# A later order of weight loads and of one product in the attention stage, and four scalings moved to GpSimd

**Trace summary.** How to read it: one execution, slowest core, us unless ns; L and a number is a source line. 1 busy time by engine, 2 the same in 40 slices (tenths; PEclk the granted TensorE clock), 3 DMA queues, 4 the chain that set the end, 5 groups by cost and what they waited for, 6 DMA issues and landing times.

```text
span 1508.1 us, 26676 instructions; the slowest of 8 cores (1495.5 to 1508.1 us)
## 1 busy us (share of the span) xinstructions
PE 1407.2 (93%) x8968; PEld 763.2 (51%) x9079; DVE 829.4 (55%) x1601; ACT 596.7 (40%) x1317; POOL 277.8 (18%) x339
## 2 busy tenths in 40 slices
PE   5999979899789989989999989999999999999996
PEld 3445645566555544445555545554454454454443
DVE  2224437677754565554434336546656656656776
ACT  4555335566345556664222224431121121121564
POOL 2111214254213345442000001100000000000111
PEclk9999999999789999999999999999999999999999
DMA  9542262331652125006321044659999999980112
GB/s 217 142 98 93 92 132 44 70 70 38 130 117 67 45 69 115 25 25 153 70 51 29 1 103 134 105 94 167 157 158 168 176 167 151 176 162 16 71 70 85
DMA packets 51532, 152.72 MB, mean 101 GB/s; under 512 B 5692, under 2 KB 27161, under 8 KB 46280
## 3 DMA queue, kind: packets, MB, share of 16 engines
q0 software_dynamic: 8352, 43.52, 19.4%
q10 hardware_dynamic: 1540, 44.00, 14.7%
q1 hardware_dynamic: 41508, 63.49, 14.4%
HBM read 173.67 MB, written 64.81 MB: 158 GB/s over the span
## 4 chain that ended last, share of the span: by engine, by line
PE 83%; DVE 4%; DMA 4%; issue 4%; ACT 3%; POOL 1%; SPq 1%; DVEq 0%; ACTq 0%; POOLq 0%
PE psum L286 74%; DMA xu<-x 2%; DMA smk<-ks 1%; PE psum L708 1%; PE psum L651 1%; DMA xr<-x 1%; ACT x2T L1330 1%; PE psum L677 1%; PE psum L849 1%; DMA kp<-kvst 1%; PE psum L742 1%; PE psum L293 1%; PE psum L782 1%; ACT jk L1320 1%; PE psum L824 0%
## 5 line engine op out<-in xcount | busy, mean ns | idle before, releaser
L286 PE MATMUL psum<-h2T,wm 128*128 128x411 bf16 (+1 forms) x1280 | 224.3, 337 | 1.1 <-ACT h2T L1286 1.1
L286 PE MATMUL psum<-wm,rT 128*128 128x512 bf16 x996 | 222.9, 381 | 1.5
L1309 ACT ACTIVATE rl<-psum 128x411 f32<-128x411 f32 (+1 forms) x160 | 81.9, 512 | 309.9 <-PE psum L286 309.8
L1719 DVE TENSOR_TENSOR xb<-psum,xb 128x512 f32<-128x512 f32 x256 | 175.0, 690 | 40.8 <-DVE xb L1719 27.1
L286 PE MATMUL psum<-wr,hT 128*128 128x512 bf16 x738 | 179.3, 389 | 3.3 <-issue 1.3
L286 PEld LDWEIGHTS psum<-h2T,wm 128*128 128x128 bf16 x1280 | 123.9, 97 | 99.7 <-issue 2.5
L1728 DVE TENSOR_TENSOR rT<-psum,rl 128x411 bf16<-128x411 f32 (+1 forms) x160 | 93.7, 586 | 125.6 <-ACT rl L1309 125.6
L286 PEld LDWEIGHTS psum<-wm,rT 128*128 128x128 bf16 x1024 | 99.8, 98 | 117.4 <-issue 1.6
L286 PE MATMUL psum<-hT,wqk 128*128 128x512 bf16 x610 | 148.8, 385 | 3.4 <-ACT q1T L1119 1.6
L286 PE MATMUL psum<-hT,t1w 128*128 128x411 bf16 (+1 forms) x640 | 119.1, 339 | 0.0
L286 PEld LDWEIGHTS psum<-wr,hT 128*128 128x128 bf16 x768 | 72.8, 101 | 79.6 <-issue 8.7
(11 more groups left out here) (234 smaller groups left out, 1991.5 us busy)
## 6 DMA issues: line engine op xcount, KB each, us to landing
ks<-ck ACTq DMA_DIRECT2D x16, 1023.5 KB, 38.7
vs<-cv ACTq DMA_DIRECT2D x16, 1023.5 KB, 30.0
wm<-w_up POOLq DMA_DIRECT2D x8, 1024.0 KB, 45.2
wm<-w_dn POOLq DMA_DIRECT2D x8, 1024.0 KB, 35.1
y<-xb SPq DMA_DIRECT2D x16, 512.0 KB, 2.6
kt<-rk SPq DMA_DIRECT2D x17, 432.0 KB, 3.5
xr<-x SPq DMA_DIRECT2D x14, 512.0 KB, 3.9
wr<-w_ret POOLq DMA_DIRECT2D x6, 1024.0 KB, 11.1
```

Source lines behind the costliest of these rows:

```text
L286: ins = T.matmul(out, lhsT=l, rhs=r, start=(i == 0), stop=(i == n - 1))
L1309: A.activation(out=rl[nu % 4][:, 0:w], in_=ps[:, nu % 4, 0:w], func=AF.Relu).then_inc(*act_up("rl", j, fi, bi))
L1719: V.tensor_tensor(out=xv, in0=ps[0:rows, bank_of["dn", j, t, hf], :], in1=xv, op=ALU.add).then_inc(*dve_dn("dadd", j, t, hf))
```

**Starting point.**

| | us |
|---|---|
| median of 3 runs | 1507.59 (1504.69 to 1509.12) |
| the profiled execution | 1509.13 |
| its span, slowest core (core 6) | 1508.1 |
| spans of cores 0 to 7 | 1501.0, 1498.6, 1499.7, 1495.5, 1495.6, 1499.7, 1508.1, 1504.2 |
| PE busy, share of the span | 1407.2 (93%) |
| DVE, ACT, POOL busy | 829.4, 596.7, 277.8 |

**Task.**

```
# per head group g: (window, dilation) = (128,1), (512,4), (2048,16); 4 heads each, 128 wide; nk = window // dilation = 128
s   = q . k * E**-0.5 + bias                  # a band of nk keys in each strided stream
m   = max(s); p = exp(s - m); den = sum(p)
o_g = p @ v / den;  lse_g = m + log(den)
alpha   = softmax over g of lse_g
att_out = sum over g of alpha_g * o_g         # merged over the three groups

# sample rows: the same for one query against the cached rows
# then: retention, gates and projections, MLP, per-layer embedding, final norm
```

**Patch.** Seven edits, all in the order of work; the arithmetic stays. The weight load of head 2 waits for `ex` of head 0, not for a projection; that of head 3 goes from step 35 to step 39, the first retention load from 54 to 59. The last of the 12 products goes from step 78 to 82 and its sum from 79 to 88, and with it the first load of the sample's value rows from 79 to 89. The first early retention product goes from step 81 to just behind the gather of step 80. The widest group's four units of head 3 are scaled by GpSimd, one instruction each, instead of VectorE, four each.

```diff
     SUM_AT = [22, 23, 28] + [20 * h + x for h in (1, 2, 3) for x in (13, 15, 19)]
+    NEW_AT[11], SUM_AT[11] = 82, 88
...
-    EARLY = {81: (0, 0), 83: (0, 1), 88: (1, 0), 90: (1, 1)}
+    EARLY = {83: (0, 1), 88: (1, 0), 90: (1, 1)}
...
             if s == 80:
                 pe_gather(3)
+                pe_ret_gemm(0, 0)
...
             if h == 3 and x_ < 16:
                 dve_scale(20 * h + x_)
-                if x_ < 4:
-                    dve_scale(20 * h + x_ + 16)
...
             h, x_ = value_step(s + 1)
-            if h is not None and h < 3 and x_ < 16:
-                pool_scale(20 * h + x_)
+            if h is not None and x_ < 16:
+                if h < 3:
+                    pool_scale(20 * h + x_)
                 if x_ < 4:
                     pool_scale(20 * h + x_ + 16)
...
             if s == 20:
-                pool.wait_ge(*at("g", "kc0", 0))
+                pool.wait_ge(*at("ex", 0))
                 load_head(2)
-            if s == 35:
+            if s == 39:
                 pool.wait_ge(*at("g", *qk_item(39)))
                 load_head(3)
-            if s == 54:
+            if s == 59:
                 pool.wait_ge(*at("g", *qk_item(59)))
                 load_ret(0)
...
-            if s == 79:
+            if s == 89:
                 sp_new_values(0)
```

**Outcome.** The edit saved 0.99% of the run time.

The changed kernel takes 1493.45 us in the median of 4 runs, beside 1508.36 us of the kernel before; the ratio is 0.9901, 95% interval 0.9873 to 0.9929. 1493 us, with 1485 to 1502, had been predicted. In some executions the cores of one die run at a lower granted clock; the comparisons and the medians of the experiments leave them out, and where a profile holds two such cores the other six are read.

A forecast was written before the change was run, and what follows sets the result against it. The prediction took TensorE as nearly full in attention, idle only in waits of in-order queues. Core 6's terms, 6 + 1.5 + 4 + 0.9 + 1.5 + 1 = 15 us saved, led to 1493 us, range 1485 to 1502.

The forecast's parts named there:

- the hole: Head 0 to 1: TensorE stands 10.6 us for ex; issuing the weight load after ex frees roughly 6 us.
- The clock term: After the stall between heads 0 and 1, clock 0.71 for 8 us; a shorter stall gives back about 1.5 us.
- The hole in head 1: TensorE waits 5.1 us behind GpSimd's scaling; issuing the next weight load after the product saves 4 us, cores 6 and 7 only.
- The later product and the earlier retention projection: Last head: moving product and sum from ahead of ex saves 0.9 us; retention product pulled ahead fills VectorE's merge, 1.5 us.
- The four wide scalings on GpSimd: Last head: scalings leave VectorE, the pacer, for GpSimd at 1.04 us each, sharing its queue with rotary additions; gain 1 us.
- The named danger: Late weight and value-row loads, or GpSimd's wide scalings at half clock, stall TensorE: about 1514 us; slower had chance 0.04.
- The sum: Attention stage, core 6: all terms together save 15 us; a core without the second hole gains 11, from 1501.

**Why the prediction was right, and where it was not.**

The time (1493 forecast, 1493.45 measured), the direction and the main mechanism were right. That the number was met so closely is in part luck: the sum had one term too small, others that brought less than forecast and one of the wrong sign, and they nearly made up for each other.

**The main cause: one small store no longer shares the DMA engines with a 1.25 MB weight load.** The prediction named it. VectorE may write `ex` of head 0 only when the store of that head's keys is done, and TensorE waits for `ex`. With only that load moved, in the kernel before, the mean span of the cores fell from 1500.3 to 1488.5 us, as with the whole change (1488.3), and the kernel took 0.9917 of its time (the whole change 0.9901). With only that load put back into the changed kernel it took 1504.33 us. With half of the load ahead of the store, the stretch up to the gather took 122.1 us, between 116.7 with none and 126.2 with the whole: it is the bytes ahead, not the place in a queue. The Trainium skill (DMA: Bandwidth & Descriptors, Issuing engines are not separate DMA queues) says that copies from SyncE and GpSimd run on the same 16 DMA engines and interleave; the trace agrees, as the store was seen after 9.7 to 11.9 us beside the load and after 1.9 to 4.4 us without it.

**Its size was set too small.** The prediction took 6 us for the hole and 1.5 us for the clock behind it; 9.5 and 1.7 us came. That the store would land in about 3 us was right (2.9 us in the mean of the cores). The step that failed is what this was worth. By the prediction's own figures it gives 10.3 - 3 = 7.3 us, not 6; the mean over the cores fell by 7.5 us, from 10.4 to 2.9. And it counted from the store's own issue, as if that would stay: the load also slowed the four small copies that SyncE issues ahead of the store, 3.0 us in the mean before (1.4 to 4.4) and 1.3 us after, so that the store now starts 1.7 us sooner. The clock term was right: on core 6, 8 us at 0.71 before, 1.00 in the stretch after the gather now.

**The hole in head 1: the cause right, its share of the time open.** The prediction blamed the next weight load, which slowed the key rows of a product that stands ahead of a scaling in GpSimd's queue, and gave 4 us on cores 6 and 7, nothing on the others. Their merge went from 14.8 and 12.3 us to 7.6, which is 7.2 and 4.7 us. With that load moved alone the product came 3.0 to 6.0 us after its key rows were issued, where it had been 10.0 to 18.0, and the kernel took 1504.85 us, ratio 0.9983 (0.9968 to 0.9998). But with only the load of head 2 moved the hole did not show either, and all three loads together (1494.57 us) were no faster than that one (1492.97). So these 4 us were not a term that adds to the first. The profiled execution was one in which cores 6 and 7 were the slowest; in executions of the kernel before without a trace others were, as core 3 with 1512.1 us.

**The later product and the earlier retention projection: near the forecast in size.** 0.9 + 1.5 us were forecast. TensorE's wait before the gather of head 3 went from 2.25 us to 1.28 on most cores, so the product's part is about 1 us as forecast. With the scalings kept on VectorE, these edits took the last head from 49.1 + 7.9 + 29.3 = 86.3 us (only the loads moved) to 48.7 + 7.3 + 28.2 = 84.2 us, so 2.1 us. About half of that lies behind the weights product, where the length of the stretch went with the clock, so how much of it is the projection's is not shown.

**The four wide scalings on GpSimd: wrong in sign.** The prediction gave 1 us of gain, as VectorE would be freed and GpSimd needs 1.04 us for each. In the changed kernel four narrow scalings on VectorE took 2.55 us beside GpSimd's on seven cores, and 0.84 us on core 1, where GpSimd had not begun its own. VectorE lost what it had been freed of, and TensorE got the last wide unit at 8.9 us after the weights, not at 8.1. With the four put back on VectorE the stretch from the weights to retention took 27.9 us in the median, with GpSimd 30.5. About 0.9 us of that is GpSimd's part; the other 1.7 us or so goes with TensorE's clock, higher on six of eight cores with VectorE and on two with GpSimd, for a reason that was not tested. The before trace had the warning: one wide scaling of VectorE took 1.75 us, not 0.74, next to an addition of GpSimd. The prediction read it as a burden of VectorE, not as a sign that the two hold each other up. The Trainium skill (SBUF — State Buffer, SBUF: two separate sides) says that VectorE in a two-port mode and GpSimd hold one port pair as "an **exclusive lock**, not a bandwidth split"; the 2.55 us for what takes 0.84 alone agrees.

**The named danger came in part, on one core.** The prediction feared late weight loads and value rows, and TensorE waiting for GpSimd's wide scalings. The wait came, from another transfer. GpSimd works in order, so the product of step 82 stands ahead of the wide scalings, and on core 1 of the changed kernel that product's key rows came late:

```profile
392.77 1.26 POOL L1834 TENSOR_TENSOR smq<-smq,smk 128x512 f32<-128x512 f32 x1 [13.28 <-DMA smk<-ks]
...
395.17 0.59 PE L682 MATMUL psum<-identb,pw 128*128 128x128 bf16 x4 [4.66 <-POOL pw L1828]
```

They had been issued at 370.56, between weight loads of retention at 369.15 and 378.37. Core 3 issued the same copies in the same order and its product did not wait, so what made them late is not shown. Core 1 needed 35.9 us from the weights to retention, the others 28.7 to 30.6, and ended at 1492.3 us, close to the slowest.

**The sum.** It was 15 us for core 6, whose own span fell by 26.2 us; for a core without the second hole it was 11, and cores 0 to 5 fell by 8.9 us in the mean. The slowest core fell by 15.7 us because another one, core 0, is the slowest now. By kernel times, the edit of head 2's load was forecast at 7.5 us and alone brought about 12 (ratio 0.9917); the other edits were forecast at 4 + 0.9 + 1.5 + 1 = 7.4 us and, with that load put back, brought about 3 (ratio 0.998).

**What to carry to other kernels.**

A small copy that something waits for should not share the DMA engines with a large load: issue the large one after the small one has landed, if its data is needed late, and look also at the small copies issued ahead of it. Moving work from a busy VectorE to an idle GpSimd is free only where VectorE isn't working on such operands at the same time; compare the time of the same instructions with and without GpSimd beside it before moving (here 2.55 us and 0.84 us for four scalings). A hole on two of eight cores counts where those two are the slowest: closing it alone gave some 2.5 us here, and nothing that could be seen on top of the first load.

**What the runs showed that was not expected.**

VectorE can stand for several instructions of GpSimd in a row, not only for one. In head 3 a step on 128x16 values, which takes 0.18 us alone, met a queue of scalings. Core 3 of the changed kernel:

```profile
365.88 4.48 DVE L1535 SCALAR_TENSOR_TENSOR sm<-sm 128x16 f32<-128x16 f32 x1
...
366.29 4.02 POOL L1828 TENSOR_TENSOR pr<-pr,sm 128x512 bf16<-128x512 bf16 x4
...
370.84 0.58 PE L709 MATMUL psum<-pT,v__75 128*128 128x128 bf16 x4 [3.42 <-DVE pT L1442]
```

It ended 0.05 us after the fourth scaling, and TensorE waited 3.42 us. On this core the step began 0.2 us behind GpSimd's issue of a weight load (365.68), which stands ahead of the four scalings, and so on the five others that were held. On core 0 of the same run it began just before that issue, at 368.10 and 368.19 us, and was not held:

```profile
368.10 0.18 DVE L1535 SCALAR_TENSOR_TENSOR sm<-sm 128x16 f32<-128x16 f32 x1
...
368.80 4.02 POOL L1828 TENSOR_TENSOR pr<-pr,sm 128x512 bf16<-128x512 bf16 x4
```

On cores 0 and 1, which escaped, the stretch from the weights product of head 2 to the gather of head 3 took 45.7 and 44.9 us; on the other six 47.9 to 48.9. With the load of head 2 put back, cores 3 and 4 escaped, with 44.9 and 45.7 us, and the other six took 48.7 to 49.7. In the kernel before, the same step took 3.49 us on all eight cores, with three scalings in the queue. With the last product moved it is four, and the block is 1 us longer. No run moved this step away from the queue; that it would bring about 3 us is read from these four cores. It does not hold in the old order of the last product: with only the load of head 2 moved one core escaped, with only the load of head 3 another, and their stretches took 50.0 and 49.9 us, no less than the others.

Some cores took 237 to 240 us for retention in place of 235.3, in the changed kernel cores 0 and 2 (239.8 each), with more of it at the lower clock (0.83 on core 2 from 440 to 450 us). Core 0 is the slowest core of the changed kernel through this. It came in several of the kernels, in these traces always on a core that had been 1.7 to 2 us quicker than most in the stretch ahead of retention, and what decides it stays open.
